# Expert choices of the first token block in pairs of heads, and norms with the scaling of tile k + 1 ahead of the low part of tile k

**Trace summary.** One profiled execution on the slowest core, in us unless ns is written; L12 is line 12 of the kernel. 1 busy time (PEld: TensorE's weight loads), 2 busy tenths in 40 slices (PEclk: granted clock), 3 DMA queues, 4 the chain that ended last, 5 costly groups with the idle time before them and its releaser, 6 DMA issues.

```text
span 3418.6 us, 28381 instructions
## 1 busy us (share of the span) xinstructions
PE 2709.7 (79%) x10044; PEld 1619.0 (47%) x10044; DVE 1605.8 (47%) x3036; ACT 996.4 (29%) x1821; POOL 1500.6 (44%) x1288
## 2 busy tenths in 40 slices
PE   3887789788886779987899983777777777777778
PEld 1576677555665546764556751222222222222223
DVE  4655643321232233333332267784677467744442
ACT  3443323344444334442315220111111111111111
POOL 1352322222322223321003315777777777777774
PEclk7899999888998879998899986999999999999999
DMA  4322203112010012210012217999999999999997
GB/s 174 111 96 87 89 1 105 56 56 62 25 31 25 25 48 73 62 51 25 19 31 87 80 43 295 409 409 409 409 409 396 409 409 409 395 409 410 409 409 316
DMA packets 183771, 664.59 MB, mean 194 GB/s; under 512 B 20176, under 2 KB 21584, under 8 KB 183504
## 3 DMA queue, kind: packets, MB, share of 16 engines
q0 software_dynamic: 147456, 536.94, 39.5%
q1 hardware_dynamic: 36176, 125.84, 11.6%
HBM read 660.60 MB, written 2.10 MB: 194 GB/s over the span
## 4 chain that ended last, share of the span: by engine, by line
DMA 19%; PE 14%; POOL 9%; DVE 6%; issue 4%; ACT 1%; ACTq 0%; DVEq 0%
PE two_banks L847 8%; DMA late_rows<-in_down,p_misc 7%; PE bank L847 6%; POOL late_rows L2345 5%; DMA early_rows<-in_down,p_misc 5%; POOL early_rows L2345 4%; DMA late_rows<-in_up,p_misc 4%; DMA early_rows<-in_up,p_misc 3%; DVE p_scr L1693 1%; DVE late_rows L2261 1%; DVE early_rows L2261 1%; DVE p_misc L2229 1%; DMA raw<-in_w_tiles 0%; DVE p_misc L2180 0%; DVE p_misc L2178 0%
## 5 line engine op out<-in xcount | busy, mean ns | idle before, releaser
L2301 POOL TENSOR_TENSOR w_low<-raw,w_high 128x1024 fp32r<-128x1024 f32 (+1 forms) x156 | 383.7, 2460 | 1203.4 <-ACT w_high L1245 1203.3
L847 PE MATMUL bank<-late_rows,p_misc 128*128 128x512 f32 x1088 | 529.8, 617 | 151.4 <-DMA late_rows<-in_up,p_misc 108.0
L847 PE MATMUL bank<-early_rows,p_misc 128*128 128x512 f32 x960 | 476.9, 623 | 190.9 <-DMA early_rows<-in_up,p_misc 168.2
L847 PE MATMUL two_banks<-x_high,w_high 128*128 128x512 f32 x1232 | 553.1, 449 | 80.9 <-DVE x_low L1693 34.9
L847 PE MATMUL two_banks<-x_low,w_high 128*128 128x512 f32 x1232 | 508.4, 413 | 0.0
L847 PE MATMUL two_banks<-x_high,w_low 128*128 128x512 f32 x1232 | 508.0, 412 | 0.0
L2261 DVE CUSTOM_DVE_ANT_0 late_rows<-late_rows,two_banks 128x1024 f32<-128x1024 f32 x272 | 330.1, 1218 | 260.0 <-DMA late_rows<-in_down,p_misc 259.7
L847 PEld LDWEIGHTS bank<-late_rows,p_misc 128*128 128x128 f32 x1088 | 189.1, 190 | 477.4 <-DMA late_rows<-in_up,p_misc 283.4
L847 PEld LDWEIGHTS bank<-early_rows,p_misc 128*128 128x128 f32 x960 | 167.9, 192 | 490.7 <-DMA early_rows<-in_up,p_misc 280.9
L2261 DVE CUSTOM_DVE_ANT_0 early_rows<-early_rows,two_banks 128x1024 f32<-128x1024 f32 x240 | 290.9, 1217 | 217.0 <-DMA early_rows<-in_down,p_misc 208.6
L1245 ACT ACTIVATE p_misc<-const,p_misc 128x128 f32<-128x128 f32 x512 | 192.3, 399 | 658.3 <-PE bank L847 617.8
(11 more groups left out here) (323 smaller groups left out, 3076.4 us busy)
## 6 DMA issues: line engine op xcount, KB each, us to landing
raw<-in_w_tiles SPq DMA_DIRECT2D x162, 512.0 KB, 3.6
raw<-in_w_ada_T SPq DMA_DIRECT2D x48, 512.0 KB, 4.4
late_rows<-in_down,p_misc POOLq DMA_INDIRECT x272, 14.7
late_rows<-in_up,p_misc POOLq DMA_INDIRECT x272, 15.1
early_rows<-in_down,p_misc POOLq DMA_INDIRECT x240, 14.3
early_rows<-in_up,p_misc POOLq DMA_INDIRECT x240, 15.0
xT<-in_xT SPq DMA_DIRECT2D x1, 2048.0 KB, 10.8
g_q<-in_w_ada_T SPq DMA_DIRECT2D x1, 2048.0 KB, 16.0
```

Source lines behind the costliest of these rows:

```text
L847: return e.matmul(o, l, r, start=start, stop=stop)
L2301: e.tensor_tensor(low, raw_tile(slot, n), high.bitcast(F32), ALU.subtract).then_inc(*pool.done(("weights", m), ("raw_free", slot, use)))
```

**Starting point.**

| what | before |
| --- | --- |
| median of 3 runs | 3413.54 us (3413.44 to 3419.34) |
| profiled execution, its own time | 3420.36 us |
| profiled execution, span | 3418.6 us |
| TensorE, VectorE, GpSimd busy | 2709.7 us (79%), 1605.8 us (47%), 1500.6 us (44%) |
| rows by indirect DMA | 147456 packets, 536.94 MB |
| one down row on VectorE (L2261) | 1217 ns, 512 times |
| one weight tile's low part on GpSimd (L2301) | 2460 ns, 156 times |
| TensorE waiting for the low parts of norms and splits (L1693, L1701) | 34.9 us in 19 waits, 16.5 us in 16 |

**Computes.**

```python
def peer_ffn(x, w_query, sub_keys, expert_down, expert_up):
    xt = x.reshape((B * S) // 128, 128, D)              # 4 blocks of 128 tokens
    def one_block(xb):
        q = (xb @ w_query).reshape(t, 8, 2, 64)         # 8 heads
        s = jnp.einsum('thpd,hpkd->thpk', q, sub_keys)
        top_s, top_i = lax.top_k(s, 16)
        cand_s = (top_s[:, :, 0, :, None] + top_s[:, :, 1, None, :]).reshape(t, 8, 256)
        cand_i = (top_i[:, :, 0, :, None] * 128 + top_i[:, :, 1, None, :]).reshape(t, 8, 256)
        best_s, best_pos = lax.top_k(cand_s, 16)
        idx = jnp.take_along_axis(cand_i, best_pos, axis=-1)
        gate = jax.nn.softmax(best_s, axis=-1)
        u = expert_down[idx]                            # 128 rows of 1024 for each token
        act = jax.nn.gelu(jnp.einsum('td,thkd->thk', xb, u), approximate=False)
        vv = expert_up[idx]
        return jnp.einsum('thk,hkd->td', gate * act, vv)
```

**Patch.** The choices of block 0 are settled for two heads at a time (`PICKED_TOGETHER`), those of blocks 1 to 3 for eight as before. The places, the one-hot picks, the expert numbers and the gates take a range of heads; for two heads a pick is over 128 x 512 elements. The scores of block 0 are all computed along with the queries' projection, into a tile of their own (`p_scores`, eight heads). The first pair's expert numbers are made before the first down row in VectorE's order, six further steps (the search of head 2 and half of head 3) follow, and the remaining steps of block 0, and then of block 1, go between the down rows: one for each row in the first three units, one for every second row later. `more_slots` now stands after the first seven transfers. The tokens of block 0 are turned during the projection, which uses TensorE's banks 2 and 3 instead of 6 and 7. A choice of blocks 1 to 3 adds a head's scores directly ahead of its search; before, one step lay between. All five norms (h1, hk, hq, h3, h4) scale tile k + 1 before the low part of tile k.

```diff
+
+
 CONST = {}
...
     o.add("norm_4", squares3)
     o.add("keys_load")
 
-    def choose(j):
+    def scores_of(j):
         for h in range(H):
             while ("pq", h) not in seen:
                 yield
             o.add("scores", j, h, o.bank(4, 6), o.bank(4, 6))
+            seen.add(("scores", j, h))
             yield
-            for half in range(2):
-                o.add("top_keys", j, h, half)
+
+    def choose(j):
+        while j > 1 and ("unit", j - 1, 1) not in seen:
+            yield
+        size = PICKED_TOGETHER[j]
+        score = scores_of(j) if j else iter(())
+        for first in range(0, H, size):
+            for h in range(first, first + size):
+                next(score, None)
+                while ("scores", j, h) not in seen:
+                    yield
+                for half in range(2):
+                    o.add("top_keys", j, h, half)
+                    yield
+                o.add("top_pairs", j, h)
                 yield
-            o.add("top_pairs", j, h)
+            o.add("places", j, first, size)
+            for q in range(2):
+                o.add("pick_a", j, q, first, size)
+                yield
+                o.add("pick_b", j, q, first, size)
+                yield
+            o.add("expert_index", j, first, size)
+            seen.add(("index", j, first))
             yield
-        o.add("places", j)
-        for q in range(2):
-            o.add("pick_a", j, q)
+            o.add("expert_gates", j, first, size)
+            seen.add(("gates", j, first))
             yield
-            o.add("pick_b", j, q)
-            yield
-        o.add("expert_index", j)
-        yield
-        o.add("expert_gates", j)
 
     def to_q(i, bank):
         o.add("pq_copy", i, bank)
         seen.add(("pq", i))
 
-    o.background(choose(0))
-    linear(D, "h4", to_q)
+    def token_rows(j):
+        tokens.extend((o.that_bank(6), o.that_bank(7)))
+        o.add("token_rows", j, tuple(tokens[-2:]))
+
+    def first_rows():
+        while ("pq", 0) not in seen:
+            yield
+        token_rows(0)
+
+    def first_choice():
+        while ("index", 0, 0) not in seen:
+            next(chooser)
+            yield
+
+    tokens = []
+    chooser = in_turn(choose, range(TB))
+    o.background(scores_of(0), first_rows(), first_choice())
+    linear(D, "h4", to_q, 2, 4)
     o.drain()
-    o.add("more_slots")
+    for _ in range(6):
+        next(chooser)
 
     units = [(j, h) for j in range(TB) for h in range(H)]
     fetched = 0
-    chooser = iter(())
     sums = {}
     for n in range(len(units) + 1):
-        if n < len(units) and units[n][1] == 1 and units[n][0] + 1 < TB:
-            chooser = choose(units[n][0] + 1)
-        if n < len(units) and units[n][1] == 0:
-            tokens = o.that_bank(6), o.that_bank(7)
-            o.add("token_rows", units[n][0], tokens)
+        if n < len(units):
+            j, h = units[n]
+            seen.add(("unit", j, h))
+            first = h - h % PICKED_TOGETHER[j]
+            while ("index", j, first) not in seen:
+                next(chooser)
+            if n and h == 0:
+                token_rows(j)
         for k in range(TOPK):
             if n < len(units):
                 j, h = units[n]
-                o.add("down", j, TOPK * h + k, fetched, tokens)
+                if fetched == EARLY_SLOTS:
+                    o.add("more_slots")
+                o.add("down", j, TOPK * h + k, fetched, tuple(tokens[-2:]))
                 fetched += 1
-                if k % 2:
+                if k % 2 or n < 3:
                     next(chooser, None)
             if n:
                 j, h = units[n - 1]
@@ -617,7 +656,10 @@
                 o.add("up", j, TOPK * h + k, fetched, sums[j])
                 fetched += 1
         if n < len(units):
-            o.add("expert_weights", *units[n])
+            j, h = units[n]
+            while ("gates", j, h - h % PICKED_TOGETHER[j]) not in seen:
+                next(chooser)
+            o.add("expert_weights", j, h)
         if n and units[n - 1][1] == H - 1:
             o.add("finish", units[n - 1][0], sums[units[n - 1][0]])
     return o.items
...
@@ -812,7 +855,7 @@
 
 
         onehot, staged = p_scr[:, 0:2048], p_scr[:, 2048:3072].rearrange("p (a t) -> p a t", a=2)
-        pair_scores = [p_scr[:, 3072 + 256 * i:3328 + 256 * i] for i in range(2)]
+        pair_scores = [p_scores[:, 256 * i:256 * i + 256] for i in range(H)]
         cand = [p_scr[:, 3584 + 256 * i:3840 + 256 * i] for i in range(2)]
         cut = [0]
 
...
@@ -1721,7 +1767,7 @@
                     *dve.done(("ada", end)))
 
             def scaled(x, k, o, scale, rstd):
-                if x != "h1":
+                if k == 0 and x != "h1":
                     previous()
                 stt(o, xT[:, k], scale, rstd, ALU.mult, ALU.mult).then_inc(*dve.done(("y", x, k)))
 
@@ -1751,9 +1797,11 @@
                     *dve.done("amul_1"))
                 e.wait_ge(*at["start_rstd"])
                 previous()
-                for k in range(KT):
-                    scaled("h1", k, start_y[:, k], amul[:, k:k + 1], start_rstd)
-                    lowered("h1", k, start_y[:, k], 0)
+                for k in range(KT + 1):
+                    if k < KT:
+                        scaled("h1", k, start_y[:, k], amul[:, k:k + 1], start_rstd)
+                    if k:
+                        lowered("h1", k - 1, start_y[:, k - 1], 0)
 
             def ada_dot(tile, slot, use, late):
                 e.wait_ge(*at["raw", slot, use])
...
+            def pick_a(j, q, first, size):
+                n = TOPK * size
+                previous()
+                tt(onehot[:, 0:TOPK * n].rearrange("p (m a) -> p m a", a=TOPK),
+                   cst("iota").unsqueeze(1).to_broadcast([P, n, TOPK]),
+                   (pa, pb)[q][:, choices(first, size)].unsqueeze(2).to_broadcast([P, n, TOPK]),
+                   ALU.is_equal).then_inc(*dve.done())
+
+            def pick_b(j, q, first, size):
+                n = TOPK * size
+                hot = onehot[:, 0:TOPK * n]
+                o4 = hot.rearrange("p (h k a) -> p h k a", h=size, a=TOPK)
+                ti = topi.rearrange("p (q m) -> p q m", q=2)[:, q, choices(first, size)]
+                previous()
+                tt(o4, o4, by_choice(ti).unsqueeze(2).to_broadcast([P, size, TOPK, TOPK]),
                    ALU.mult).then_inc(*dve.done())
                 previous()
-                e.tensor_reduce((i1, i2)[q], onehot.rearrange("p (m a) -> p m a", a=TOPK), AX.X, ALU.add).then_inc(
-                    *dve.done())
...
+            def expert_index(j, first, size):
+                ch, k = chosen[j % 2], choices(first, size)
+                previous()
+                stt(i1[:, k], i1[:, k], float(P), i2[:, k], ALU.mult, ALU.add).then_inc(*dve.done())
+                previous()
+                if j > 1 and first == 0:
                     e.wait_ge(*at["up", j - 2, P - 1])
-                e.tensor_copy(ch["idx"].bitcast(I32), i1).then_inc(*dve.done(("index", j)))
-                tt(by_choice(ch["gate"]), by_choice(best), by_choice(best)[:, :, 0:1].to_broadcast([P, H, TOPK]),
-                   ALU.subtract).then_inc(*dve.done(("gate_in", j)))
-
-            def expert_gates(j):
-                g3 = by_choice(chosen[j % 2]["gate"])
-                e.wait_ge(*at["gate_exp", j])
-                e.tensor_reduce(tot, g3, AX.X, ALU.add).then_inc(*dve.done())
-                previous()
-                e.reciprocal(tot, tot).then_inc(*dve.done())
-                previous()
-                tt(g3, g3, tot.unsqueeze(2).to_broadcast([P, H, TOPK]), ALU.mult).then_inc(*dve.done())
+                e.tensor_copy(ch["idx"].bitcast(I32)[:, k], i1[:, k]).then_inc(*dve.done(("index", j, first)))
+                tt(by_choice(ch["gate"][:, k]), by_choice(best[:, k]),
+                   by_choice(best[:, k])[:, :, 0:1].to_broadcast([P, size, TOPK]), ALU.subtract).then_inc(
+                       *dve.done(("gate_in", j, first)))
+
+            def expert_gates(j, first, size):
+                g3 = by_choice(chosen[j % 2]["gate"][:, choices(first, size)])
+                sums = tot[:, first:first + size]
+                e.wait_ge(*at["gate_exp", j, first])
+                e.tensor_reduce(sums, g3, AX.X, ALU.add).then_inc(*dve.done())
+                previous()
+                e.reciprocal(sums, sums).then_inc(*dve.done())
...
@@ -2338,8 +2404,8 @@
 
             def fetch(name, j, m, n):
                 slot = slot_of(n)
-                if m < 2:
-                    e.wait_ge(*at["index", j])
+                if m % (TOPK * PICKED_TOGETHER[j]) == 0:
+                    e.wait_ge(*at["index", j, m // TOPK])
                 if n >= GATHER_SLOTS:
                     e.wait_ge(*at["row_used", n - GATHER_SLOTS])
                 e.indirect_dma_start(

```

More of the change, by code:

```diff
@@ L30 @@
 LEVELS = 7
+PICKED_TOGETHER = (2, 8, 8, 8)
 CONST = {}
@@ L698, in build @@
```

(92 more changed lines are left out.)

**Estimate beforehand.** From the first fetch on, the transfers of rows were taken to bind, at 410 GB/s. The sum was 3413.5 - 18 (norms) - 15 (earlier start of the fetches) = 3380 us, with a range of 3364 to 3397 us.

**Effect.** New time over old: 0.9847, so faster.

The changed kernel takes 3363.68 us (median of 4 runs, 3361.31 to 3365.50) against 3415.35 us for the kernel before, measured beside it: a ratio of 0.9847, with a 95% interval of 0.983 to 0.9864. It is about 52 us faster; the forecast was 33 us, and the time lies just under the forecast range of 3364 to 3397 us.

A forecast was written before the change was run, and what follows sets the result against it.

The forecast's parts named there:

- the norms: In the five norms: the next scaling fills VectorE's wait for ScalarE, counted as a gain of 18 us.
- the choice of experts in pairs of heads: At the start of the fetches: fetches 32 us earlier, 17 us given back as idle transfers, leaving a gain of 15 us.
- the time that a norm lays open to TensorE: In the norms, which TensorE follows tile by tile: about 5 us exposed for each of five, 25 us in all.
- The discount: Behind the norms: 25 us cut to 18, as the product that follows may be held by its clock or its weights.
- the earlier fetches: At the start: the eighth row fetch goes out near 2046.65 us instead of 2080, 32 us earlier.
- idle transfers: In the first three units of down rows: VectorE needs about 45, 43 and 54 us against 41, losing 17 us.
- The way to a slower kernel: Blocks 1 to 3: searches directly behind their scores stall 24 heads 2 us each, about 3430 us; slower had chance 0.02.

**Why the forecast had the right direction and missed the size.**

**The main cause of the gain is the norms, and the forecast gave them 18 us; they are worth 45.4.** With the new order of the norms alone the kernel took 3370.27 us against 3415.65. The forecast range missed because of this term, which was 27.4 us too small. The rest of the change, the choice of experts in pairs of heads, was put at 15 us and alone measured 6.3 us, 8.7 us too large; the two errors partly cancel, and that the forecast missed by only 19 us is owed to that. The two parts measured alone add up to the whole (51.7 us).

**The step that failed is the time that a norm lays open to TensorE.** The forecast saw that the next scaling fills the 0.79 us in which VectorE waited for ScalarE, and took 1.5 us for a tile instead of 2.33. That mechanism is right. Its own tile times give 0.83 us a tile, 6.6 us over the eight tiles of a norm and 33 us over five norms, but it put about 5 us a norm and 25 in all, without a reason for the difference, and then cut that to 18. The traces show 1.33 us a tile and 6.0 to 7.5 us a norm. These are the times from the start of a norm's first low part to the end of its last one (the chain), and from there to the end of the second weight tile's products, in the kernel before and in the one with the norms alone:

| norm | chain before | chain after | behind it, before | behind it, after |
| --- | --- | --- | --- | --- |
| first (h1) | 16.17 us | 9.58 us | 13.1 us | 13.0 us |
| second (hk) | 17.05 us | 9.59 us | 12.1 us | 9.2 us |
| third (hq) | 17.04 us | 9.59 us | 16.1 us | 13.5 us |
| fourth (h3) | 15.92 us | 9.07 us | 12.4 us | 9.2 us |
| fifth (h4) | 15.04 us | 9.07 us | 10.3 us | 8.1 us |

The chains together are 34.3 us shorter, where the forecast said 25 before its discount. A small part comes from a wait that the change also leaves out, that of each scaling for the end of the low part before it. The first norm never had that wait and got 6.6 us shorter, the second, which had it, 7.5 us; so it is worth about 0.9 us in each of three norms, 2.6 us of the 34.3.

**The discount was taken in the wrong direction.** The forecast cut 25 us to 18, as the following product might be held by its clock or its weights. In all norms but the first, TensorE takes up a norm's tiles one by one, and with the shorter chain it idles less between them. Two stretches of the whole change, at the fourth norm and behind its end at 1215.7 us, show the clock (the number before the last two), and then two of the kernel before, at the end of the fourth norm and behind it (it ends at 1254.2 us):

```profile
1211.00:1217.00 6.00, 4.86 (x17) 2.43 (x15) 4.65 (x8) 3.28 (x6) 0.87 (x1) 1.00 0.00 0
1217.00:1223.00 6.00, 4.80 (x19) 3.62 (x20) 1.31 (x1) 3.29 (x5) 3.89 (x2) 1.00 0.37 107
```

```profile
1246.00:1254.00 8.00, 6.15 (x12) 2.89 (x11) 5.12 (x8) 3.03 (x5) 0.00 (x0) 0.50 0.00 0
1254.00:1264.00 10.00, 8.29 (x19) 5.48 (x20) 0.96 (x2) 3.92 (x6) 4.71 (x2) 0.56 0.37 105
```

Before, TensorE had waited for each tile and stood at 0.50 (1.2 GHz) through the norm and at 0.56 in the 10 us behind it; after, it is at 1.00 (2.4 GHz) before the norm ends, and the next weight tile starts fast. The two columns on the right of the table sum this up: 64.0 us before and 53.0 us after, 11.0 us less. With the 34.3 us of the chains that makes 45.4 us, as much as the medians differ by. The spans of these two traces differ by 49.7 us; most of the other 4 us lie between the first and the second norm, in a stretch that took 602.5 to 605.2 us in the three traces with the new order and 604.9 to 607.6 us in the three with the old one; what of it is owed to the change is not shown.

That the clock alone is worth something was shown apart: with filler products between the tiles of four norms and VectorE's chains unchanged, the kernel took 3407.49 us, a gain of 2 to 9 us. The Trainium skill, "TensorE: Matmul & The Clock Gate", Part 1, says that the default state is throttled and activity releases it; the traces agree, 0.50 with gaps in the second norm and 0.76 with filler in them. Behind the third norm the filler brought the clock from 0.62 to 1.00 and the end of the second weight tile from 16.1 to 13.5 us behind the chain, which is where the new order brings it; there the clock explains all of it. Around the end of the other three norms with filler the clock was back at 0.50 for 3 to 10 us, and the filler gave 3.3 us of the 8.3 that the new order gives. How much of the rest is the clock is not shown.

**The choice in pairs does what was forecast and gives more of it back.** Alone it gained 6.3 us (3409.32 against 3415.65). The forecast took the earlier fetches at 32 us and 17 us of idle transfers off that, as VectorE would have too much to do. The eighth fetch, the first that waits for the queries' end, came 29.4 us earlier, and 20.5 us of that were lost behind it. The reason is the one that was given: in the whole change, the down rows of the first three units take VectorE 44.5, 46.0 and 52.1 us (45, 43 and 54 forecast) against 41 us that the transfers need for 32 rows. (In the first unit only 16 rows are fetched, so there the load is further above the need than the forecast's comparison says.) A slot comes free only when its row is used, so GpSimd issues 13 row tiles in 20 us instead of 17. What is lost stays lost, but for some 7 us that the kernel before loses too, only later, when it makes its own choices of block 1: from then on the transfers run at about 409 GB/s in both kernels. When the steps of block 1 were kept to every second down row, the kernel took 3349.63 us, 14 us less than the changed kernel. So the urgent part is block 0, and the loss came mostly from doing block 1 at the same pace.

**The way to a slower kernel came once, not 24 times.** It rested on searches waiting for their scores, now directly ahead of them and behind an up product in TensorE's order, with a stall of 2 us for each of 24 heads and about 3430 us in the end. VectorE's waits for scores in the whole change, first between 2000 and 2200 us and then from 2200 to 3340 us (total us, times, longest):

```profile
DVE p_misc L2234 <- ACT p_scores L1291: 5.3, 2, 4.1
```

```profile
DVE p_misc L2234 <- ACT p_scores L1291: 6.4, 4, 3.0
```

Six waits, 11.7 us in all, where 24 of 2 us were feared. But the longest lies just in the overloaded start, at the first scores of block 1:

```profile
2076.94 0.29 DVE L2234 MAX8 p_misc<-p_scores 128x8 f32<-128x128 f32 x1 [4.12 <-ACT p_scores L1291]
```

TensorE did eight products of up rows directly before these scores, after 11.8 us in which it waited for what they are multiplied with. This wait is 4.1 of the 46.0 us of the second unit, and the forecast's 17 us had no term for it; what it cost the kernel was not measured apart.

**What to carry to other kernels.**

Where two engines hand a tile back and forth and a third follows them, start the next tile on the first engine before taking up the second half of this one; the gain is at least the wait times the number of tiles (0.79 us times eight here, 6.3 of the 7.5 us by which the second norm got shorter), and more where the follower's clock rises because it idles less. Multiply such a wait out before you put a rounder, smaller number in its place. Where a start is pulled forward by splitting preparatory work, add up the load of the engine that frees the buffers, unit by unit, against the transfers' time, and keep only the urgent steps at the fast pace. When a term of a sum is discounted for a second-order effect, look in the rows which way the effect acts first.

**What the runs showed of the hardware that was not expected.**

An operation of 0.75 us on VectorE was followed by the next 0.66 to 0.67 us after its own start where nothing waited between them (41.49 to 42.16 us in the first norm of the kernel before), and 0.79 us after it where the next waited for its end (678.03 to 678.82 us in the second norm of the same kernel). The Trainium skill, "VectorE: DVE Perf Modes", section "The DRAIN you can't avoid", says of copies that a semaphore between operations costs nothing extra; here the wait costs 0.12 to 0.13 us between two operations on 128x512 float32, and the measurement decides. The forecast counted each operation with its duration, 1.5 us for the two of a tile; started 0.66 us apart they take 1.33 us.

While VectorE was overloaded, the DMA engines' busy share was 0.89 to 0.96 at 313 to 362 GB/s; at 409 GB/s it was 1.02 to 1.03. Per byte the transfers kept the engines busy 5 to 13% longer when rows were issued late: at 322 GB/s the rate was down by 21% and the share by only 11%. So the share alone hides about half of the lost rate; the number in GB/s shows it.
